# Hybrid encoder step: the recurrence's PSUM banks placed by hand with early key turns, a third weight buffer in the input projections, and own buffers for one weight piece of the dense layer

**Profiler page.** How to read it: one execution, slowest core, us unless ns; L and a number is a source line. 1 busy time by engine, 2 the same in 40 slices (tenths; PEclk the granted TensorE clock), 3 DMA queues, 4 the chain that set the end, 5 groups by cost and what they waited for, 6 DMA issues and landing times.

```text
span 1748.3 us, 26391 instructions
## 1 busy us (share of the span) xinstructions
PE 1680.1 (96%) x9515; PEld 1399.5 (80%) x9515; DVE 1284.9 (73%) x1484; ACT 1044.9 (60%) x1177; POOL 96.9 (6%) x58
## 2 busy tenths in 40 slices
PE   5899998999989989999999999999999999999997
PEld 2787578999979875877888878888888888888885
DVE  2566345666455843559889899898898898998986
ACT  2353434444343543466777777777777777777774
POOL 0000100000000000000001011010010010010100
PEclk8999999999999999999999999999999999999998
DMA  9582264445436414279999999999999999999993
GB/s 366 221 315 101 90 231 173 169 168 180 169 133 248 154 49 141 104 263 349 374 360 365 380 345 398 363 364 370 373 371 387 364 362 372 343 399 368 351 384 118
DMA packets 111401, 486.67 MB, mean 278 GB/s; under 512 B 9974, under 2 KB 10134, under 8 KB 98912
## 3 DMA queue, kind: packets, MB, share of 16 engines
q1 hardware_dynamic: 106128, 475.71, 72.8%
q0 software_dynamic: 5200, 9.97, 2.0%
HBM read 480.66 MB, written 12.53 MB: 282 GB/s over the span
## 4 chain that ended last, share of the span: by engine, by line
PE 88%; DVE 6%; ACT 2%; issue 2%; DMA 1%; SPq 0%; POOL 0%; DVEq 0%; ACTq 0%; POOLq 0%
PE bank L1144 17%; PE bank L1123 11%; PE bank L1125 11%; PE bank L1124 11%; PE bank L649 8%; PE bank L651 7%; PE bank L650 7%; PE bank L694 2%; DVE u_lo L2208 2%; PE bank L657 1%; PE bank L1133 1%; PE bank L825 1%; PE bank L887 1%; DVE wm_lo L1646 1%; PE bank L664 1%
## 5 line engine op out<-in xcount | busy, mean ns | idle before, releaser
L2208 DVE TENSOR_TENSOR u_lo<-xring,u_hi 128x2048 fp32r<-128x2048 f32 x335 | 764.2, 2289 | 93.0 <-ACT u_hi L1525 88.1
L1525 ACT ACTIVATE u_hi<-xring 128x2048 fp32r<-128x2048 f32 x335 | 640.7, 1915 | 51.6 <-PE bank L1144 48.7
L1123 PE MATMUL bank<-u_hi,hg_hi 128*128 128x512 f32 x896 | 362.5, 405 | 4.7 <-DVE u_lo L2208 4.7
L1125 PE MATMUL bank<-u_hi,hg_lo 128*128 128x512 f32 x896 | 350.7, 391 | 0.0
L1124 PE MATMUL bank<-u_lo,hg_hi 128*128 128x512 f32 x896 | 349.8, 390 | 0.0
L1123 PEld LDWEIGHTS bank<-u_hi,hg_hi 128*128 128x128 f32 x896 | 168.2, 188 | 41.8 <-DVE u_lo L2208 7.7
L1125 PEld LDWEIGHTS bank<-u_hi,hg_lo 128*128 128x128 f32 x896 | 168.2, 188 | 36.3
L1124 PEld LDWEIGHTS bank<-u_lo,hg_hi 128*128 128x128 f32 x896 | 168.7, 188 | 31.2
L649 PE MATMUL bank<-hm_hi,wm_hi 128*128 128x288 f32 x480 | 149.0, 310 | 14.9 <-DVE wm_lo L1646 7.3
L650 PE MATMUL bank<-hm_hi,wm_lo 128*128 128x288 f32 x480 | 143.8, 300 | 0.0
L651 PE MATMUL bank<-hm_lo,wm_hi 128*128 128x288 f32 x480 | 143.2, 298 | 0.0
(11 more groups left out here) (334 smaller groups left out, 2410.1 us busy)
## 6 DMA issues: line engine op xcount, KB each, us to landing
xring<-w_moe SPq DMA_DIRECT2D x336, 1024.0 KB, 7.0
ring<-w_ada SPq DMA_DIRECT2D x32, 1536.0 KB, 7.0
ring<-w_win SPq DMA_DIRECT2D x22, 1024.0 KB, 6.4
ring<-w_up SPq DMA_DIRECT2D x22, 1024.0 KB, 4.8
ring<-w_down SPq DMA_DIRECT2D x8, 1408.0 KB, 5.9
ring<-w_wo SPq DMA_DIRECT2D x8, 1024.0 KB, 4.8
ring<-w_wqb SPq DMA_DIRECT2D x2, 1152.0 KB, 5.8
ring<-w_wkvb SPq DMA_DIRECT2D x2, 1024.0 KB, 5.5
```

The lines of the kernel that those rows point to most:

```text
L1123: mm(banks[p % 2][:, :], hg_hi[:, k], w_hi, start=k == 0, stop=False)
L1125: last = mm(banks[p % 2][:, :], hg_lo[:, k], w_hi, start=False, stop=k == KD - 1)
L1525: A(u_hi[:, split_at(p, c)], xring[:, r * UNITW:(r + 1) * UNITW], ACT.Copy).then_inc(sem("u_hi_done"), counts)
L2208: v.tensor_tensor(u_lo[:, s], xring[:, r * UNITW:(r + 1) * UNITW], u_hi[:, s].bitcast(F32), ALU.subtract).then_inc(sem("u_lo_done"), counts)
```

**Old kernel.**

| | before |
|---|---|
| timed runs, median (lowest to highest) | 1747.65 us (1746.85 to 1747.72) |
| profiled execution, own time | 1750.2 us |
| its span | 1748.3 us |
| TensorE matmul busy | 1680.1 us (96%) |
| TensorE weight load busy | 1399.5 us (80%) |
| VectorE busy | 1284.9 us (73%) |
| ScalarE busy | 1044.9 us (60%) |
| granted TensorE clock, mean over the span | 0.985 of full speed |
| share of TensorE in the chain that ended last | 88% |
| idle TensorE before the dense layer's piece (waiting for `wf_lo`) | 4.0 us |

**Task.**

```python
def _trunk(x, c, pos, hg_state, ckv_past, kpe_past, p, lower):
    sc = jax.nn.silu(c)
    for l in range(DEPTH):
        mod = jnp.einsum('bd,dn->bn', sc, p['ada_w'][l]) + p['ada_b'][l]
        sh1, sc1, g1, sh2, sc2, g2 = [m[:, None, :] for m in jnp.split(mod, 6, axis=-1)]
        h = _rms(x, p['norm1_w'][l]) * (1 + sc1) + sh1
        y, s_l, ckv_l, kpe_l = _token_mixers(h, ...)
        x = x + g1 * y
        h = _rms(x, p['norm2_w'][l]) * (1 + sc2) + sh2
        f = _swiglu(h, ...) if l % 2 == 0 else _moe(h, ...)
        x = x + g2 * f

def _token_mixers(h, pos, lb, hg_state, ckv_past, kpe_past, p, l):
    proj = jnp.einsum('bld,dn->bln', h, p['w_in'][l])
    hq, hf, hi, hg, cq, ckv, kpe = jnp.split(proj, IN_SPLITS, axis=-1)
    one_minus_f = (1.0 - lb) * jax.nn.sigmoid(-hf)
    logf = jnp.log1p(-one_minus_f)
    o, s_new = _hgrn_scan(silu(hq), one_minus_f, hi, logf, s0)   # S_t = diag(f_t) S_{t-1} + k_t v_t^T, o_t = S_t^T q_t
    o = _rms(o, p['hg_onorm_w'][l]) * jax.nn.silu(hg)
    qh = jnp.einsum('blr,rn->bln', _rms(cq, p['mla_qa_norm_w'][l]), p['mla_wqb'][l])
    q_nope = _rms(qh[..., :NOPE_DIM], p['mla_qn_nope_w'][l])
    q_pe = _rope(_rms(qh[..., NOPE_DIM:], p['mla_qn_rope_w'][l]), pos)
    kv = jnp.einsum('bsr,rn->bsn', ckv_all, p['mla_wkvb'][l])
    k_nope = _rms(kv[..., :NOPE_DIM], p['mla_kn_nope_w'][l])
    ...
    y = jnp.einsum('bln,nd->bld', jnp.concatenate([o_hg, o_mla], -1), p['w_o'][l])

def _swiglu(h, wg, wu, wd):
    a = jax.nn.silu(jnp.einsum('bld,df->blf', h, wg)) * jnp.einsum('bld,df->blf', h, wu)
    return jnp.einsum('blf,fd->bld', a, wd)
```

**Modification.** In the recurrence every PSUM bank is named by hand, the turns of the decayed keys go between the query products, VectorE copies them out earlier and makes the first state before the last query, the last sum of squares of the queries goes behind the first state update, the third state behind the first key, and both `keep_busy` calls go. The wait for the cached rows stands before the second key product. In each layer's input projection the third tile gets a split buffer of its own (in space that `bcum` and `tmp` use later), rounded while the normalised input is still being rounded. In the dense layer the third piece (tile 1, gate half) gets space at the end of `aT_hi` and `aT_lo` and is split before the norm's finish; the loops over tiles are cut differently for it, one iteration shorter and with the last one written out.

VectorE's `weights_rest` and `up_piece_rest`, and TensorE's `tile_product`, take their buffers from the two new functions in the same way; their hunks are left out.

```diff
@@ -250,34 +250,43 @@
...
             use(("sc", l, h))
+        from_first = at[0] - 9
+        def near(name, away):
+            use(name, (from_first + away) % 8)
         for j in range(1, 5):
-            use(("q", l, j))
-            use(("ss", l, "q%d" % (j - 1)))
-            use(("sx", l, j - 1))
-        use(("q", l, 5))
-        use(("ss", l, "q4"))
-        for h in range(HEADS):
-            use(("kd", l, h))
-        use(("ss", l, "q5"))
+            near(("q", l, j), (1, 4, 6, 1)[j - 1])
+            near(("ss", l, "q%d" % (j - 1)), 3)
+            near(("sx", l, j - 1), (2, 5)[(j - 1) % 2])
+            for h in ((), (0,), (1,), (2, 3))[j - 1]:
+                near(("kd", l, h), (7, 0)[h % 2])
+        near(("q", l, 5), 4)
+        near(("ss", l, "q4"), 3)
+        near(("u", l, 0), 7)
+        near(("ss", l, "q5"), 3)
+        near(("u", l, 1), 0)
+        near(("u", l, 2), 2)
+        for j in range(3):
+            near(("cache", l, j), (5, 6, 1)[j])
+        for j in range(2):
+            near(("rotq", l, j), (3, 4)[j])
+        products, sums = [7, 5, 6, 3, 0, 2, 7, 5, 6, 3, 0, 2], [1, 4] * 6
+        for j in range(8):
+            near(("k", l, j), products.pop(0))
+            if j:
+                near(("ss", l, "k%d" % (j - 1)), sums.pop(0))
+            if j < HEADS:
+                near(("o", l, j), products.pop(0))
+            if 1 <= j <= HEADS:
+                near(("ss", l, "o%d" % (j - 1)), sums.pop(0))
+        near(("ss", l, "k7"), sums.pop(0))
+        for b in range(5):
+            near(("v", l, b), (7, 5, 6, 3, 0)[b])
+        not_scores = [a for a in (2, 1, 4, 7, 5) if (from_first + a) % 8 not in (2, 3)]
         for g in range(3):
-            use(("u", l, g))
-        for j in range(3):
-            use(("cache", l, j))
-        for j in range(2):
-            use(("rotq", l, j))
-        for j in range(8):
-            use(("k", l, j))
-            if j:
-                use(("ss", l, "k%d" % (j - 1)))
-            if j < HEADS:
-                use(("o", l, j))
-            if 1 <= j <= HEADS:
-                use(("ss", l, "o%d" % (j - 1)))
-        use(("ss", l, "k7"))
-        for b in range(5):
-            use(("v", l, b))
-        for g in range(3):
-            use(("ckvo", l, g))
+            near(("ckvo", l, g), not_scores[g])
         use(("s", l, 0), 2)
@@ -358,6 +367,10 @@
...
         scope[0] = ExitStack()
+        sb("below_third", NP * T + 3 * KEYS)
+        third = sb("third_hi", D, F32R)[:, :], sb("third_lo", D, F32R)[:, :]
+        scope[0].close()
+        scope[0] = ExitStack()
         arena = sb("arena", ARENA)
@@ -560,6 +574,18 @@
...
+        def split_weights(n):
+            if n % (NP + KD) == 2:
+                return third
+            return wm_hi[:, n % 2], wm_lo[:, n % 2]
+        def split_piece(j, u):
+            if (j, u) == (1, 0):
+                return aT_hi[:, NF * T - D:NF * T], aT_lo[:, NF * T - D:NF * T]
+            return wf_hi[:, u], wf_lo[:, u]
         VBLK = ((0, 128), (128, 128), (256, 32), (288, 128), (416, 128))
@@ -798,8 +824,6 @@
...
                     o = use(("o", l, h))
-                    if h == 0:
-                        keep_busy(o, 4)
                     await_done(pe, ("sx", l, h))
@@ -839,16 +863,16 @@
...
                     turn_and_levels(j - 1)
+                    for h in ((), (0,), (1,), (2, 3))[j - 1]:
+                        to_tokens(("kd", l, h), k128[:, h])
                 query(5)
                 query_squares(4)
-                for h in range(HEADS):
-                    to_tokens(("kd", l, h), k128[:, h])
-                query_squares(5)
-                keep_busy(use(("u", l, 0)), 3)
                 pe.wait_ge(sem("kd_tok_ready"), 8 * (l + 1))
...
                     state_update(g, n)
+                    if g == 0:
+                        query_squares(5)
                 pe.wait_ge(sem("cache_loaded"), 48 * (l + 1))
@@ -861,7 +885,6 @@
...
                 wk = slab(POS["wkvb", l, 0], 2048).rearrange("p (k n) -> p k n", k=2)
-                pe.wait_ge(sem("ckv_all_ready"), 2 * (l + 1))
@@ -870,6 +893,8 @@
...
                     o = use(("k", l, j))
+                    if j == 1:
+                        pe.wait_ge(sem("ckv_all_ready"), 2 * (l + 1))
                     for k in range(2):
@@ -1038,15 +1063,17 @@
...
                             for k in range(KD):
-                                w = [x[:, u, 128 * k:128 * k + 128] for x in (wf_hi, wf_lo)]
+                                w = [x[:, 128 * k:128 * k + 128] for x in split_piece(j, u)]
                                 last = three(banks[2 * (j % 4) + u][:, 0:TH], w, h_hi[:, k * TH:(k + 1) * TH],
...
-                    with pe.Fori(0, NF // NSLOT) as q:
-                        for j in range(NSLOT):
-                            up(q, j + 1)
-                    up(NF // NSLOT, 1)
+                    up(0, 1)
+                    with pe.Fori(0, NF // NSLOT - 1) as q:
+                        for j in range(2, NSLOT + 2):
+                            up(q, j)
+                    for j in range(2, NSLOT + 2):
+                        up(NF // NSLOT - 1, j)
                     for k in range(KD):
@@ -1271,6 +1298,8 @@
...
                         shifted(k)
+                    if k == 6 and which == 0:
+                        round_weights((NP + KD) * l + 2)
                     if k:
@@ -1288,15 +1317,15 @@
...
                 act.wait_ge(slot_full[slot_of(POS["up", 0, 0] + j)], q * 16 + fills(POS["up", 0, 0] + j))
-                A(wf_hi[:, u], ring[:, s:s + D], ACT.Copy).then_inc(sem("ffn_hi"), 1)
+                A(split_piece(j, u)[0], ring[:, s:s + D], ACT.Copy).then_inc(sem("ffn_hi"), 1)
...
                 _, c, at = mixer_tile(n)
-                if n >= 2:
+                if n >= 2 and n % (NP + KD) != 2:
                     take(act, mixer_tile(n - 2)[0])
                 act.wait_ge(slot_full[slot_of(at)], fills(at))
-                A(wm_hi[:, n % 2], ring[:, c:c + D], ACT.Copy).then_inc(sem("mixer_hi"), 1)
+                A(split_weights(n)[0], ring[:, c:c + D], ACT.Copy).then_inc(sem("mixer_hi"), 1)
@@ -1331,7 +1360,7 @@
...
                     take(act, name)
-                    if p + 2 < NP:
+                    if 0 < p < NP - 2:
                         round_weights((NP + KD) * l + p + 2)
@@ -1451,6 +1480,7 @@
...
                     modulation_rows(("n2 behind", 0))
+                    round_up_piece(0, 1, 0)
                     r = RMS[0, "n2"]
@@ -1493,12 +1523,15 @@
...
                     nc.scalar.preload_act_table_set("silu_and_others")
-                    hidden(0, 0, lambda u: round_up_piece(0, 1, u), True)
-                    with act.Fori(0, NF // NSLOT) as q:
-                        for j in range(1, NSLOT + 1):
+                    hidden(0, 0, lambda u: round_up_piece(0, 1, u) if u else None, True)
+                    hidden(0, 1, lambda u: round_up_piece(0, 2, u))
+                    with act.Fori(0, NF // NSLOT - 1) as q:
+                        for j in range(2, NSLOT + 2):
                             hidden(q, j, lambda u: round_up_piece(q, j + 1, u))
-                    hidden(NF // NSLOT, 1, round_down_piece)
-                    round_a(NF // NSLOT, 1)
+                    for j in range(2, NSLOT + 1):
+                        hidden(NF // NSLOT - 1, j, lambda u: round_up_piece(NF // NSLOT - 1, j + 1, u))
+                    hidden(NF // NSLOT - 1, NSLOT + 1, round_down_piece)
+                    round_a(NF // NSLOT - 1, NSLOT + 1)
                     for d in range(2, KD * DOWN_PIECES):
@@ -1906,8 +1939,8 @@
...
-                def to_tokens(kind, dst, ready):
-                    for h in range(HEADS):
+                def to_tokens(kind, dst, ready, heads=range(HEADS)):
+                    for h in heads:
                         name = (kind, l, h)
@@ -1971,11 +2004,13 @@
...
                 level_operands(3)
-                for j in range(2, 5):
+                for j in range(2, 4):
+                    to_tokens("kd", kd_tok, sem("kd_tok_ready"), (j - 2,))
                     query(j)
-                to_tokens("kd", kd_tok, sem("kd_tok_ready"))
+                to_tokens("kd", kd_tok, sem("kd_tok_ready"), (2, 3))
+                query(4)
+                new_state(0, "state_one")
                 query(5)
-                new_state(0, "state_one")
                 for j in range(3):
@@ -1996,11 +2031,12 @@
...
                 new_state(1, "state_last")
-                new_state(2, "state_new")
                 for j in range(8):
...
                         mixed(j)
+                    if j == 0:
+                        new_state(2, "state_new")
                 for g, (t0, n) in enumerate(TB):
@@ -2096,6 +2133,7 @@
...
                     modulation_sums(("n2", l))
+                    up_piece_rest(0, 1, 0)
                     modulation_sums(("n2 behind", l))
@@ -2136,12 +2174,15 @@
...
```

(23 more changed lines are left out.)

**After the run.** The edit saved 1.6% of the run time.

| | before | after |
|---|---|---|
| timed runs, median (lowest to highest) | 1747.25 us (1746.57 to 1747.72) | 1720.38 us (1719.54 to 1720.70) |
| ratio after to before, 95% interval | | 0.9842 (0.9830 to 0.9854) |
| profiled execution, own time | 1750.2 us | 1720.09 us |
| its span | 1748.3 us | 1718.3 us |
| TensorE matmul busy | 1680.1 us (96%) | 1662.6 us (97%) |

The ratio is worth 27.6 us. The median before has one execution more in it than the table ahead of the change. Between the two profiled spans lie 30.0 us; 2.8 of them lie ahead of the first input projection, where the change does nothing (TensorE's weights landed 1.1 us earlier and the clock stood longer at its upper level).

The account below looks back on a forecast made before the run. The prediction took TensorE to bound the kernel (1680 us busy of 1748). Recurrence 11, input projections 4.5, dense layer 2.5 and clock 1.5 sum to 19.5 us off 1747.65, so 1728 us, range 1719 to 1738.

Parts of the forecast that it names:

- The recurrence: Recurrence of both layers: 7.5 us of TensorE waits and unread matmuls go, 5.5 us gained per layer, 11 us in two.
- new waits: Recurrence: VectorE and ScalarE lose some slack, which brings new waits of about 2 us per layer.
- The query stretch: Recurrence, layer 0: waits of 0.69 us for the last key turn and 0.69 for key copies go, with 1.46 of unread matmuls.
- an exchange: Recurrence: 1.99 us of later unread matmuls go, and new waits of about 2 us per layer come.
- The strongest counter-case: Key phases: without unread matmuls the clock falls, 25 us of matmuls per layer slow up to twofold, about 1752 us; slower by over 0.2%: 0.03.
- The input projections: Third and fourth tiles' waits of 2.15 and 1.81 us for the weights' low parts shrink; about 4.5 us gained in both layers.
- the step that failed: Input projections: the fourth tile stays behind VectorE, whose clears stand ahead of its subtraction, so only 2 to 2.5 of 4 us go.
- The fear: Input projections: the extra rounding stands ahead of the last operand roundings and may delay them; no size given.
- The dense layer: Dense layer: the 4.05 us wait goes, of which about 2.5 us stay gained.
- The next piece's new wait: Dense layer: the next piece must still be split in time, after a table load, leaving about 2.5 of 4.05 us gained.
- The differently cut loops: Loops over tiles, cut differently for the dense layer's third piece: they cost nothing visible.
- The clock: TensorE's clock: halved stretches follow the waits that go; without them perhaps 1.5 us more gained.

**Why the forecast had the direction right and the size too small.**

The time fell from 1747.25 to 1720.38 us, ratio 0.9842 (0.9830 to 0.9854). The forecast was 1728 us, within 1719 to 1738; it put the gain at 19.5 us and 27.6 came, so the time lies 1.4 us inside the range's edge. The direction and the places of the gain were right; each of the four terms was too small, the clock's most.

Two names are used below. The query stretch of a layer goes from its first query product to the products of the recurrence's states; the key stretch goes from its first key product to the value products, with the mixed outputs between the keys. The turns are transposes of the decayed keys, and the unread matmuls are those whose results nothing reads.

**The main cause** is that TensorE waits less in the recurrence. With that part alone the kernel gained 15.7 us (12.9 to 18.7). Most of this is the numbers of the PSUM banks: with these alone, and the order and the unread matmuls as before, it gained 11.9 us (9.1 to 14.9), part of it through the clock. The first mixed output had waited 2.65 us in each layer, not for its data but for its bank, which the second state's product still held while VectorE rotated the queries. The page of the Trainium skill "PSUM — Partial Sum Buffer", section "PSUM bank collisions raise a hardware error", wants PSUM guarded with semaphores by bank. The traces agree that the kernel does so: unread matmuls, which read no state, waited these 2.65 us for VectorE to read another product out of the bank, and with other bank numbers and nothing else changed they did not wait.

**The recurrence** was forecast at 5.5 us per layer: 7.5 us of waits and unread matmuls, less 2 us of new waits. The new wait came at 1.91 us in each layer, so that step was right. The profiles show 6.7 us per layer where the clock is the same, 13.4 in two, which lies within the 12.9 to 18.7 of this part's own run. The sum counted only the waits up to the first mixed output; two more of 0.33 and 0.28 us behind it went too, and the key stretch fell by 3.3 us (24.82 to 21.49 us, both at the upper clock level) instead of 2.6. The query stretch, forecast at 0.69 + 1.46 + 0.69 = 2.84 us, fell by 3.69 us; 0.28 of this came back in the next stretch, where the last sum of squares went. All of this came from the order and from taking the unread matmuls out: with new banks alone the query stretch took 24.43 us, 24.42 before. No run tells the order's share from that of the unread matmuls.

**The key stretch** shows an exchange that the forecast had in its total but not in its place. With new banks alone it took 21.10 us with 2 us of unread matmuls in it. With the whole change to the recurrence, and nothing else, it took 21.49 us in layer 0 without them: the unread matmuls went, and the wait for the third state, now behind the first mixed output, took their place.

**The unread matmuls.** The strongest counter-case said that without them the clock would fall and the time would come to 1752 us. Taken out of the kernel before, with nothing else changed, the clock did fall: 1751.38 us, ratio 1.0019 (1.0009 to 1.0029), with a mean granted clock of 0.85 and 0.84 in the two stretches that hold the state and key products, where it had been 1.00 and 0.95. That the number is so near 1752 is chance, as the case spoke of the whole change. Put back into the kernel after, they cost 9.4 us (about 3 us either way) instead, of which some 6 us are their own time and the rest was not found. So in this kernel they were worth their time only while the waits were there; the change removed most of the waits, and the case did not come about. The Trainium skill, page "TensorE: Matmul & The Clock Gate", section "A second HAM failure mode: psum-queue depth-cycling", tells of short TensorE idles between groups of matmuls, from cycling PSUM banks, that make the clock swing between its two levels. The trace without the unread matmuls agrees in the wait for a bank: behind its 2.66 us in layer 0 the first mixed output's four matmuls took 1.22 us instead of 0.61. A wait for data did the same in one layer only: behind 1.98 us the 24 state matmuls took 4.66 us in layer 0 and 3.13 us, as before, in layer 1.

**The input projections** were forecast at 4.5 us in both layers and gave 8.2 us (in the profiles 4.43 and 3.49). A tile here is 128 output columns with weights of their own. In layer 0 the step that failed was that the fourth tile would stay behind VectorE's clears (the zeroing of buffers that the recurrence uses later). The clears stand behind the third tile's subtraction on VectorE; with the third tile split early, this subtraction and the clears came 2.9 us sooner, counted from the projection's first product. The fourth tile's low part was ready at 56.53 us, before TensorE asked for it at 56.77: the wait of 1.81 us became none. In layer 1 the step was right: the fourth tile still waited for the low part behind the clears, 0.69 us where it had been 0.29. There the third tile's 2.15 us went, and the rest of the 3.49 us, some 1.7 us, is clock (granted 0.96 before, 0.98 after). The fear that the additional rounding would hold up the last operand roundings did not show: TensorE ran through the first two tiles without a wait (partly at the lower clock in that execution, which may have hidden a short one).

**The dense layer** was forecast at 2.5 us and gave 3.5 us by the ratios (about 3 us either way), 4.1 us by the profiles. The piece with buffers of its own no longer waited 4.05 us. The next piece's new wait was put too long: it is 1.07 us, as ScalarE rounds that piece right behind the table load and the first activations. The rest, 1.15 us, is clock. The differently cut loops cost nothing, as forecast: the last 960 matmuls of the up and gate products took 128.67 us before and 128.66 us after.

**The clock** was forecast at 1.5 us in all, and this is the term that was most too small. An estimate from the two profiles gives about 4.5 us: 1.7 in the projection of layer 1, 1.15 behind the dense layer's wait, and 1.7 between the value products and the expert layer in layer 1 (106.31 to 104.65 us, granted clock 0.97 and 1.00). The key stretches give nothing to it: one of the two was at a lower mean clock before (0.94, layer 1) and one after (0.93, layer 0). These shares can't be given to one part of the change each with certainty, since the stretch at the lower level (1.2 GHz) moved from layer to layer among executions: with new banks alone neither key stretch had one, and the one of layer 1 shrank by 5.38 us, that of layer 0 by 3.72. That and the 2.8 us at the start of the profiled execution are why the parts are judged here by what each was worth when run apart.

**What to carry to other kernels.**

Where banks or buffers are given out in turn, look for the wait whose releaser is not the consumer's operand: renumbering adds no instruction and was the largest single piece here. Matmuls that only keep the clock up belong to the waits they stand by: here, taking them out alone cost 3.3 us, and leaving them in once the waits had gone cost 9.4 us. Take the waits out first, then try the kernel without the matmuls. When work is moved ahead of a chain on an in-order engine, everything behind it on this engine moves too, so price the followers with their new start.

**What the runs showed of the hardware that was not expected.**

- With the unread matmuls taken out, a wait of 1.98 us on TensorE was followed in layer 0 by a stretch at the lower clock (24 matmuls in 4.66 us) and in layer 1 by none (the same 24 in 3.13 us). With the unread matmuls in place and waits of 0.69 us, they took 3.13 us in both layers.
- A fall back to 1.2 GHz cost 1.15 us behind the dense layer's wait of 4.05 us and 1.7 us in a key stretch: at 0.93 it took 23.17 us in layer 0, and the same work at 1.00 took 21.49 us in layer 1, with the same 1.9 us wait in both. So the same wait need not end in the same clock.
